# A hybrid decoder layer on eight cores: every twelfth weight panel of the second FFN multiplied as plain float32, and all high halves made by ScalarE

## The chip, the cores and the metric

One Trainium2 chip, one program on 8 cores (cores 0 to 3 are one die, 4 to 7 the other). Each core computes 64 of the 512 tokens of the output by itself; there is no exchange between cores. The metric is the device time of the slowest core in microseconds (us), lower is better.

## The reference

A decoder layer for 512 tokens of width 1024, all in float32: a first SwiGLU FFN (hidden width 2816), a mixer with a Mamba-2 branch and a sparse attention branch, a second SwiGLU FFN, and a last RMSNorm. Only the second FFN and the norm behind it are touched or spoken of here.

```python
def swiglu(x, w_gate, w_up, w_down):
    return (jax.nn.silu(x @ w_gate) * (x @ w_up)) @ w_down

x = x + 0.5 * swiglu(rms_norm(x, ffn1_norm), ffn1_w_gate, ffn1_w_up, ffn1_w_down)
x = x + hybrid_mixer(rms_norm(x, mix_norm), ...)
x = x + 0.5 * swiglu(rms_norm(x, ffn2_norm), ffn2_w_gate, ffn2_w_up, ffn2_w_down)
return rms_norm(x, final_norm)
```

## The kernel before, in words

**Precision by splitting.** TensorE multiplies float32r operands (a float32 rounded to fewer bits) in one pass. To keep more of the float32, each operand is split into a high half (the value rounded to float32r) and a low half (the value minus the high half). Weights arrive as panels of 128 x 1024 float32 (512 KB) in buffers `raw`. ScalarE makes the high half `wH` of a panel (a copy that rounds, `split_hi`), VectorE subtracts to make the low half `wL` (`split_lo`).

**The program order.** One list `STEPS` gives the order of the whole work; each engine walks it and does its part. There are 240 panels, numbered in the order of use. The second FFN has panels 174 to 239: 44 of kind `up2` and 22 of kind `down2`. It is worked in 11 units of 256 hidden columns. A unit in mid-stage takes six panels: `up2(u,0)`, `up2(u,1)`, the turn of the unit before (`uturn`), `up2(u,2)`, `up2(u,3)`, then two panels `down2(u-2, 0)` and `down2(u-2, 1)`.

**What a panel costs on TensorE.** In this stage the 64 own tokens are the stationary operand, high and low half side by side (128 columns: `aS` for up2, `hS` for down2), and the weights stream through. `own` does a panel as four matmuls of 512 columns: for each of its two blocks one with `wH` and one with `wL`.

**Between panels, per unit.** After `up2(u,3)` ScalarE copies the bank to `tm` (`evacuate`). TensorE adds the two halves of the tokens and turns them by four small matmuls with `fold2`. ScalarE takes SiLU (into `Dn`), VectorE multiplies (into `sqacc` or `rms`, the buffers of `hid2`), ScalarE makes the high half in `hS` (`high_hidden2`), VectorE the low half (`low_hidden2`). Ahead of the first evacuation of this stage VectorE must have made the reciprocal `rstd2` (shown as `rstd`), after a small product `rt` on TensorE. At the stage's end there are two turns and the final norm.

**How far the engines run ahead.** Six pairs of `wH` and `wL` form a ring. `split_ahead` lets ScalarE and VectorE go up to five panels beyond the one that TensorE is at in the list; a high half waits for TensorE to be done with the former user of its pair. Steps in `HOLD` make no splits. Weights come over SyncE's DMA queue into 23 `raw` buffers at this point: `load(p)` waits until VectorE has subtracted the panel that had the buffer before.

**The high halves in the second FFN.** Every sixth panel (`hi_on_dve`: panels 174, 180, 186 to 234, eleven of them) has its high half made by VectorE instead of ScalarE, by a `tensor_copy` on its line 973. Two semaphores count the high halves, `hi_act` and `hi_dve`.

Of the kernel before, what the change touches and what calls it, by code (L numbers as in the profile page):

```python
# [20 lines left out]
F32 = mybir.dt.float32  # L21
F32R = mybir.dt.float32r
ALU = mybir.AluOpType
ACT = mybir.ActivationFunctionType
# [43 lines left out]


LOGIT_AT, ATT_AT, TOP_ROUNDS = 11, 20, 2  # L70
MIX = [s for g in range(G) for s in [("B", g), ("C", g)] + [("x", 4 * g + j) for j in range(4)]]
CONVS = [s for s in MIX if s[0] != "C"]

# [91 lines left out]
PANEL, AUX, N_PANELS, N_AUX = {}, {}, 0, 0  # L165
# [6 lines left out]
TOK0, FFN2 = PANEL[("tok", CH - 1)], PANEL[("up2", 0, 0)]  # L172


def product(step):

    kind = step[0]
    if kind == "down1":
        return (kind, step[1] // 3)
    if kind in ("own", "up2"):  # L180
        return (kind, step[1])
    if kind in WIDE:
        return (kind, step[2])
    return step
# [26 lines left out]
SPLIT_OF, SPLIT_BEFORE, _slots, _last = [], [], deque(range(SPLIT_A)), {}  # L211
for _n in range(N_PANELS):
    if _n == MIX_FREE + SPLIT_A:
        _slots.extendleft(range(SPL - 1, SPLIT_A - 1, -1))
    SPLIT_OF.append(_slots[0])
    SPLIT_BEFORE.append(_last.get(_slots[0]))
    _last[_slots[0]] = _n
    _slots.rotate(-1)


def split_ahead(done):
# [6 lines left out]
SLOT_OF, BEFORE, FREED, _slots, _last, _new = [], [], [], deque(), {}, 0  # L228
# [15 lines left out]
FIRST_WINDOW = FREED.index(MIX[-1])  # L244
LAP = [SLOT_OF[:n].count(SLOT_OF[n]) for n in range(N_PANELS)]


def hi_on_dve(p):

    return p >= FFN2 and p % 6 == 0  # L250


HI_COUNT = []
for _n in range(N_PANELS):
    HI_COUNT.append(1 + sum(hi_on_dve(q) == hi_on_dve(_n) for q in range(_n)))

WIDTH = [SLOT] * N_PANELS
for _s in STEPS:
# [51 lines left out]
def build_layer(nc, x, w, const, outT):  # L310
    ctx = ExitStack()
    with ctx:
# [10 lines left out]
        raw = [sb(f"raw{i}", [SLOT]) for i in range(RAW_SLOTS[0][0])]  # L323
        wH = [sb(f"wH{i}", [SLOT], F32R) for i in range(SPLIT_A)]
# [115 lines left out]
        def sem(name):  # L440
            return ent(nc.semaphore(name))

        raw_ready = [sem(f"raw_ready{i}") for i in range(len(FREED))]
        hi_act, hi_dve, lo_done, panel_done, aux_done, tok_done = [sem(n) for n in (
            "hi_act", "hi_dve", "lo_done", "panel_done", "aux_done", "tok_done")]
        x_loaded = [sem(f"x_loaded{i}") for i in range(4)]
        gains_loaded, const_loaded, const_made = sem("gains_loaded"), sem("const_loaded"), sem("const_made")
        ahi_done, alo_done, sq_done, sqacc_done, x_done = [sem(n) for n in (
# [41 lines left out]
                eng.wait_ge(panel_done, PANEL[step] + panels_of(step))  # L490

        def wait_lo(eng, p):
            eng.wait_ge(lo_done, p + 1)

        def wait_hi(eng, p):
            eng.wait_ge(hi_dve if hi_on_dve(p) else hi_act, HI_COUNT[p])

        def wait_slot(eng, p):

            eng.wait_ge(raw_ready[SLOT_OF[p]], (LAP[p] + 1) * 16)  # L500
            if SPLIT_BEFORE[p] is not None:
                eng.wait_ge(panel_done, SPLIT_BEFORE[p] + 1)
            elif p >= MIX_FREE:

                eng.wait_ge(panel_done, MIX_FREE)
# [39 lines left out]
        @block.sync  # L545
        def _(sp):
            def load(p):
                if BEFORE[p] is not None:

                    wait_lo(sp, BEFORE[p])  # L550
                elif FREED[SLOT_OF[p]] == MIX[-1] and (SLOT_OF[p] - FIRST_WINDOW) // 2 < KD // 2 - 1:

                    sp.wait_ge(window_used, (SLOT_OF[p] - FIRST_WINDOW) // 2 + 1)
                elif FREED[SLOT_OF[p]]:

                    wait_product(sp, FREED[SLOT_OF[p]])
                sp.dma_start(raw[SLOT_OF[p]][:, 0:WIDTH[p]], w[p, :, 0:WIDTH[p]]).then_inc(raw_ready[SLOT_OF[p]], 16)

            for k in range(4):
                sp.dma_start(xT[:, 2 * k:2 * k + 2], x[:, 2 * k:2 * k + 2]).then_inc(x_loaded[k], 16)  # L560
                if k in (0, 2):
                    load(k // 2)
            for p in range(2, N_PANELS):
                load(p)
            for c in range(2):
                sp.wait_ge(out_ready, c + 1)
                sp.dma_start(outT[:, 4 * c:4 * c + 4], x3[:, 4 * c:4 * c + 4]).then_inc(out_sent, 16)
            sp.wait_ge(out_sent, 32)
# [121 lines left out]
        def _(act):  # L690
            A = nc.scalar.activation
            state = {"split": 0}

            def split_hi(upto):

                while state["split"] < upto:
                    p = state["split"]
                    state["split"] += 1
                    if not hi_on_dve(p):
                        wait_slot(act, p)  # L700
                        A(wH[SPLIT_OF[p]][:, 0:WIDTH[p]], raw[SLOT_OF[p]][:, 0:WIDTH[p]], ACT.Copy).then_inc(hi_act, 1)  # L701

            def silu_before(i):

# [83 lines left out]
            for step in STEPS:  # L788
# [22 lines left out]
                elif kind == "down1" and step[1] % 3 == 2:  # L811
                    n = step[1] // 3
# [20 lines left out]
                elif kind == "turn":  # L833
# [5 lines left out]
                    elif u[0] == "q":  # L839
                        b = REP * int(u[1])  # L840
# [5 lines left out]
                    else:  # L846
                        b = (KD if u[1] == "a" else 0) + 4 * int(u[2])
# [11 lines left out]
                elif kind in ("B", "x"):  # L859
                    n = CONVS.index(step)  # L860
# [46 lines left out]
                elif kind == "ptr":  # L907
                    b = step[1]
# [4 lines left out]
                elif kind == "pv":  # L913
# [3 lines left out]
                    for half in range(2):  # L917
                        rows, cols = slice(half * HD, half * HD + HD), slice(half * OWN, half * OWN + OWN)
                        ins = A(oS[rows, 4 * c:4 * c + 4, 0:OWN], src[rows, :, cols], ACT.Copy)
# [8 lines left out]
                elif kind == "oturn":  # L928
# [3 lines left out]
                    if c == 1:  # L932

                        act.wait_ge(x2_done, 2)
                        for half in range(2):
                            ins = A(squares[:, :, half], x2[:, 0:KD], ACT.Square)
# [23 lines left out]
        def _(dve):  # L960
            V = nc.vector
# [4 lines left out]
            def split_lo(upto):  # L966

                while state["split"] < upto:
                    p = state["split"]
                    state["split"] += 1  # L970
                    if hi_on_dve(p):
                        wait_slot(dve, p)
                        V.tensor_copy(wH[SPLIT_OF[p]][:, 0:WIDTH[p]], raw[SLOT_OF[p]][:, 0:WIDTH[p]]).then_inc(hi_dve, 1)  # L973
                    wait_hi(dve, p)
                    V.tensor_tensor(wL[SPLIT_OF[p]][:, 0:WIDTH[p]], raw[SLOT_OF[p]][:, 0:WIDTH[p]],  # L975
                                    wH[SPLIT_OF[p]][:, 0:WIDTH[p]].bitcast(F32), ALU.subtract).then_inc(lo_done, 1)
# [140 lines left out]
            for step in STEPS:  # L1117
# [18 lines left out]
                elif kind == "down1" and step[1] % 3 == 2:  # L1136
                    n = step[1] // 3
# [74 lines left out]
                elif kind in ("B", "x"):  # L1212
                    n = CONVS.index(step)
# [14 lines left out]
                elif kind == "xtr":  # L1228

                    k = step[1]  # L1230
# [27 lines left out]
                elif kind == "y":  # L1258
# [6 lines left out]
                    for half in range(2):  # L1265
                        rows, cols = slice(half * HD, half * HD + HD), slice(half * OWN, half * OWN + OWN)
# [89 lines left out]
        def _(pe):  # L1356
# [39 lines left out]
            def own(step, halves, k, k_last):  # L1396

                p, out = PANEL[step], out_of(step)[:]
                wait_lo(pe, p)
                for b in range(2):  # L1400
                    cols = slice(b * UNIT, (b + 1) * UNIT)
                    mm(out, halves[:, 2 * k + b], wH[SPLIT_OF[p]][:, cols], start=k == 0 and b == 0, stop=False)  # L1402
                    ins = mm(out, halves[:, 2 * k + b], wL[SPLIT_OF[p]][:, cols], start=False, stop=k == k_last and b == 1)  # L1403
                ins.then_inc(panel_done, 1)
# [259 lines left out]
```

## Time and profile before

| | |
|---|---|
| time, median of 3 runs | 853.83 us (853.14 to 854.0) |
| the profiled execution's own time | 852.96 us |
| its span on the slowest core (core 6) | 851.2 us |
| spans of the eight cores | 846.0 to 851.2 us |
| mean granted TensorE clock of the cores | 0.964 to 0.968 |
| busy: TensorE, VectorE, ScalarE | 785.3, 517.0, 409.3 us |

The span runs from the first to the last instruction of a core; the time holds 1.8 us more around it. Busy time is an average over stages with different limits, so the second FFN (from about 749 us to 842 us of the span) has to be read by itself. A matmul's duration in the trace includes its way through the array, so in a stream of matmuls the step from one start to the next is the cost, and it is shorter than the duration. In this trace a plain float32 matmul shows as two passes (two records), a float32r one as one.

### The profile page before, as it was taken

The numbers are of one execution on the slowest core, as the hardware profiler recorded it, in microseconds if no ns is written. First come the engines' busy times: TensorE is split into PE (matmuls) and PEld (weight loads), VectorE is DVE, ScalarE is ACT, GpSimd is POOL, SyncE is SP. The second block draws the span as 40 slices with busy tenths as digits, with TensorE's granted clock in tenths as the row PEclk, the third lists the DMA queues.
The fourth block names the chain that finished last, engine by engine and source line by source line (L and its number), as shares of the span: only waits on it lengthen the run. The fifth ranks groups of instructions, "written<-read, shape, count | busy, mean of one in ns | idle before, by whom it ended". The sixth has DMA issues, their size and how long they took to land.

```text
span 851.2 us, 9580 instructions; the slowest of 8 cores (846.0 to 851.2 us)
## 1 busy us (share of the span) xinstructions
PE 785.3 (92%) x3560; PEld 626.3 (74%) x3560; DVE 517.0 (61%) x664; ACT 409.3 (48%) x539; POOL 112.0 (13%) x134
## 2 busy tenths in 40 slices
PE   2999999999999999999998988979889989879995
PEld 1788888888888888888876766857778767667664
DVE  2743333333333333344868999878657677889994
ACT  3632222222222222224426655677568666677773
POOL 3122222212222000001400110210020030000000
PEclk9899999999999999999999999989999998989998
DMA  7332233222222223323534355444324879999950
GB/s 222 105 123 80 95 99 99 99 99 85 89 93 82 98 94 96 104 67 119 171 103 147 128 163 158 150 144 148 125 99 152 271 232 336 334 322 339 328 182 13
DMA packets 35806, 127.54 MB, mean 150 GB/s; under 512 B 4192, under 2 KB 4512, under 8 KB 35760
## 3 DMA queue, kind: packets, MB, share of 16 engines
q1 hardware_dynamic: 35424, 126.80, 45.3%
q8 instruction: 29, 0.48, 0.2%
q0 software_dynamic: 192, 0.11, 0.2%
q14 instruction: 17, 0.14, 0.1%
q10 hardware_dynamic: 144, 0.02, 0.0%
HBM read 126.64 MB, written 0.26 MB: 149 GB/s over the span
## 4 chain that ended last, share of the span: by engine, by line
PE 61%; DVE 27%; ACT 5%; issue 4%; DMA 2%; SPq 0%; POOL 0%; ACTq 0%; DVEq 0%
PE bank L1379 17%; PE bank L1380 17%; PE bank L1381 17%; DVE wL L975 15%; ACT wH L701 3%; DVE yc L1010 2%; PE bank L1402 2%; PE bank L1403 2%; DMA raw<-w 2%; DVE score L996 1%; DVE top L995 1%; PE bank L1489 1%; PE bank L1563 1%; PE bank L1556 1%; DVE wH L973 1%
## 5 line engine op out<-in xcount | busy, mean ns | idle before, releaser
L975 DVE TENSOR_TENSOR wL<-raw,wH 128x1024 fp32r<-128x1024 f32 (+2 forms) x240 | 293.1, 1242 | 212.4 <-ACT wH L701 211.1
L701 ACT ACTIVATE wH<-raw 128x1024 fp32r<-128x1024 f32 (+2 forms) x229 | 230.8, 1037 | 76.4 <-PE bank L1381 62.1
L1379 PE MATMUL bank<-aH,wH 128*128 128x512 f32 (+1 forms) x568 | 230.5, 406 | 21.9 <-DVE wL L975 16.1
L1380 PE MATMUL bank<-aL,wH 128*128 128x512 f32 (+1 forms) x568 | 225.3, 397 | 0.0
L1381 PE MATMUL bank<-aH,wL 128*128 128x512 f32 (+1 forms) x568 | 225.3, 397 | 0.0
L1379 PEld LDWEIGHTS bank<-aH,wH 128*128 128x128 f32 x568 | 110.0, 194 | 51.6 <-DVE wL L975 10.5
L1380 PEld LDWEIGHTS bank<-aL,wH 128*128 128x128 f32 x568 | 109.9, 193 | 26.2 <-issue 2.2
L1381 PEld LDWEIGHTS bank<-aH,wL 128*128 128x128 f32 x568 | 109.7, 193 | 25.2
L1402 PE MATMUL bank<-wH,aS 128*128 128x512 f32 x176 | 74.2, 422 | 4.4 <-issue 2.8
L1403 PE MATMUL bank<-wL,aS 128*128 128x512 f32 x176 | 71.6, 407 | 0.0
L1380 PE MATMUL bank<-hL,wH 128*128 128x512 f32 x176 | 69.8, 396 | 0.0
L1379 PE MATMUL bank<-hH,wH 128*128 128x512 f32 x176 | 69.8, 396 | 0.0
L1381 PE MATMUL bank<-hH,wL 128*128 128x512 f32 x176 | 69.8, 396 | 0.0
L765 ACT ACTIVATE hH<-hid 128x512 fp32r<-128x512 f32 x22 | 13.9, 632 | 113.2 <-POOL hid L617 113.2
L617 POOL TENSOR_TENSOR hid<-gate_a,up_s 128x512 f32<-128x512 f32 x22 | 28.4, 1291 | 188.3 <-DVE up_s L981 160.3
L1402 PEld LDWEIGHTS bank<-wH,aS 128*128 128x128 f32 x176 | 34.5, 196 | 17.1 <-issue 10.2
L1489 PEld LDWEIGHTS bank<-fold,tm 128*128 128x128 f32 x240 | 32.2, 199 | 12.2 <-issue 10.1
L761 ACT ACTIVATE gate_a<-gate_s 128x512 f32<-128x512 f32 x22 | 13.9, 632 | 56.3 <-DVE gate_s L981 56.3
L1403 PEld LDWEIGHTS bank<-wL,aS 128*128 128x128 f32 x176 | 34.6, 197 | 6.8
L981 DVE TENSOR_TENSOR up_s<-bank,rstd 128x512 f32<-128x512 f32 x22 | 15.2, 691 | 40.2 <-PE bank L1381 40.2
L1489 PE MATMUL bank<-fold,tm 128*128 128x64 f32 (+1 forms) x240 | 31.7, 278 | 8.3 <-ACT tm L755 8.2
L1380 PEld LDWEIGHTS bank<-hL,wH 128*128 128x128 f32 x176 | 33.1, 188 | 8.1
(256 smaller groups left out, 877.3 us busy)
## 6 DMA issues: line engine op xcount, KB each, us to landing
raw<-w SPq DMA_DIRECT2D x221, 512.0 KB, 4.4
raw<-w SPq DMA_DIRECT2D x16, 448.0 KB, 3.1
xT<-xT_in SPq DMA_DIRECT2D x4, 512.0 KB, 12.6
raw<-w SPq DMA_DIRECT2D x2, 444.0 KB, 3.0
raw<-w SPq DMA_DIRECT2D x1, 296.0 KB, 2.5
outT<-xsk SPq DMA_DIRECT2D x2, 128.0 KB, 1.8
convc<-convc POOLq DMA_DIRECT2D x1, 60.0 KB, 8.3
gains<-gains ACTq DMA_DIRECT2D x1, 16.0 KB, 6.2
```

Source lines behind the costliest of these rows:

```text
L617: gp.tensor_tensor(hid[:], gate_a[:], up_s[:], ALU.mult).then_inc(hid_done, 1)
L701: A(wH[SPLIT_OF[p]][:, 0:WIDTH[p]], raw[SLOT_OF[p]][:, 0:WIDTH[p]], ACT.Copy).then_inc(hi_act, 1)
L761: A(gate_a[:], gate_s[:], ACT.Silu).then_inc(silu_done, 1)
L975: V.tensor_tensor(wL[SPLIT_OF[p]][:, 0:WIDTH[p]], raw[SLOT_OF[p]][:, 0:WIDTH[p]], wH[SPLIT_OF[p]][:, 0:WIDTH[p]].bitcast(F32), ALU.subtrac ...
L981: return V.tensor_tensor(dst, out_of(step)[:, 0:cols.stop - cols.start], rstd[:, cols], ALU.mult)
L1010: chain.link(STT(y, xp[n % 2][:, k:k + T], convc[:, blk, k:k + 1], y, ALU.mult, ALU.add))
L1379: mm(out, h, rh(b), start=first and b == 0, stop=False)
L1380: mm(out, h, rl_(b), start=False, stop=False)
L1381: ins = mm(out, l, rh(b), start=False, stop=last and b == blocks - 1)
L1402: mm(out, halves[:, 2 * k + b], wH[SPLIT_OF[p]][:, cols], start=k == 0 and b == 0, stop=False)
L1403: ins = mm(out, halves[:, 2 * k + b], wL[SPLIT_OF[p]][:, cols], start=False, stop=k == k_last and b == 1)
L1489: ins = mm(out[:, j * w_:(j + 1) * w_], tm[n % TM_RING][:, j * P:(j + 1) * P], fold, start=True, stop=True)
```

## The change

Panels 180, 192, 204, 216 and 228 (`whole`: in the second FFN and a multiple of 12) are not split. `own` multiplies their two blocks straight from `raw` as plain float32, with the stationary operand read as float32 too. The six other panels whose high half VectorE made (174, 186, 198, 210, 222, 234) get it from ScalarE like the rest. A whole panel takes no pair of the ring, and its `raw` buffer comes free when TensorE is done with it. The two semaphores of the high halves become one, and the counts skip whole panels.

```diff
+WHOLE_EVERY = 12
+def whole(p):
+    return p >= FFN2 and p % WHOLE_EVERY == 0
...
+    if whole(_n):
+        SPLIT_OF.append(None)
+        SPLIT_BEFORE.append(None)
+        continue
     SPLIT_OF.append(_slots[0])
...
-def hi_on_dve(p):
-    return p >= FFN2 and p % 6 == 0
...
@@ sync: load(p)
-                if BEFORE[p] is not None:
+                if BEFORE[p] is not None and whole(BEFORE[p]):
+                    sp.wait_ge(panel_done, BEFORE[p] + 1)
+                elif BEFORE[p] is not None:
                     wait_lo(sp, BEFORE[p])
@@ scalar: split_hi
-                    if not hi_on_dve(p):
-                        wait_slot(act, p)
-                        A(wH[...], raw[...], ACT.Copy).then_inc(hi_act, 1)
+                    if whole(p):
+                        continue
+                    wait_slot(act, p)
+                    A(wH[...], raw[...], ACT.Copy).then_inc(hi_done, 1)
@@ vector: split_lo
-                    if hi_on_dve(p):
-                        wait_slot(dve, p)
-                        V.tensor_copy(wH[...], raw[...]).then_inc(hi_dve, 1)
+                    if whole(p):
+                        continue
                     wait_hi(dve, p)
@@ tensor: own
-                wait_lo(pe, p)
+                if whole(p):
+                    pe.wait_ge(raw_ready[SLOT_OF[p]], (LAP[p] + 1) * 16)
+                else:
+                    wait_lo(pe, p)
                 for b in range(2):
                     cols = slice(b * UNIT, (b + 1) * UNIT)
+                    if whole(p):
+                        ins = mm(out, halves[:, 2 * k + b].bitcast(F32), raw[SLOT_OF[p]][:, cols],
+                                 start=k == 0 and b == 0, stop=k == k_last and b == 1)
+                        continue
                     mm(out, halves[:, 2 * k + b], wH[SPLIT_OF[p]][:, cols], start=k == 0 and b == 0, stop=False)
                     ins = mm(out, halves[:, 2 * k + b], wL[SPLIT_OF[p]][:, cols], start=False, stop=...)
```

How it moves the work on VectorE, at the start of the second FFN (the numbers behind `raw`, `wH` and `wL` are buffers; `raw_163` holds panel 180, `raw_171` panel 186). Before:

```order
L975 TENSOR_TENSOR wL_58<-raw_161,wH_54 128x1024
L975 TENSOR_TENSOR wL_59<-raw_50,wH_55 128x1024
L975 TENSOR_TENSOR wL_60<-raw_162,wH_56 128x1024
L973 CAST wH_109<-raw_163 128x1024
L975 TENSOR_TENSOR wL_111<-raw_163,wH_109 128x1024
L975 TENSOR_TENSOR wL_112<-raw_177,wH_110 128x1024
L975 TENSOR_TENSOR wL_57<-raw_178,wH_53 128x1024
L1328 RECIPROCAL rstd_83<-rms_82 128x1
```

And of the change:

```order
L980 TENSOR_TENSOR wL_58<-raw_161,wH_54 128x1024
L980 TENSOR_TENSOR wL_59<-raw_50,wH_55 128x1024
L980 TENSOR_TENSOR wL_60<-raw_162,wH_56 128x1024
L980 TENSOR_TENSOR wL_111<-raw_177,wH_109 128x1024
L980 TENSOR_TENSOR wL_112<-raw_178,wH_110 128x1024
L1333 RECIPROCAL rstd_83<-rms_82 128x1
```

The copy and the subtraction of panel 180 are gone from in front of the reciprocal.

On ScalarE, one unit in mid-stage, from the SiLU of `uturn(3)` to that of `uturn(4)` (`raw_176` holds panel 197, `raw_52` panel 198, `raw_49` panel 199, `raw_161` panel 200). Before:

```order
L949 ACTIVATE Dn_141<-bank 128x128
L701 ACTIVATE wH_54<-raw_167 128x1024
L701 ACTIVATE wH_55<-raw_51 128x1024
L755 ACTIVATE tm_126<-bank,rstd_83 128x512
L769 ACTIVATE hS<-sqacc 128x2x64
L701 ACTIVATE wH_56<-raw_176 128x1024
L701 ACTIVATE wH_110<-raw_49 128x1024
L701 ACTIVATE wH_53<-raw_161 128x1024
L949 ACTIVATE Dn_142<-bank 128x128
```

And of the change:

```order
L955 ACTIVATE Dn_141<-bank 128x128
L707 ACTIVATE wH_110<-raw_167 128x1024
L707 ACTIVATE wH_53<-raw_51 128x1024
L761 ACTIVATE tm_126<-bank,rstd_83 128x512
L775 ACTIVATE hS<-sqacc 128x2x64
L707 ACTIVATE wH_54<-raw_176 128x1024
L707 ACTIVATE wH_55<-raw_52 128x1024
L707 ACTIVATE wH_56<-raw_49 128x1024
L707 ACTIVATE wH_109<-raw_161 128x1024
L955 ACTIVATE Dn_142<-bank 128x128
```

This unit has six high halves in place of five; in the next one (with panel 204, a whole one) there are five as before.

## Rows read from the trace of the kernel before

**Rows 1.** The page: the span, VectorE's busy time, DMA issues of SyncE.

```profile
span 851.2 us, 9580 instructions; the slowest of 8 cores (846.0 to 851.2 us)
DVE 2743333333333333344868999878657677889994
raw<-w SPq DMA_DIRECT2D x221, 512.0 KB, 4.4
```

**Rows 2.** Windows: PE, PEld, DVE, ACT, POOL busy us (count), granted clock, DMA share, GB/s.

```profile
780.00:800.00 20.00, 18.86 (x83) 13.31 (x83) 19.90 (x24) 15.10 (x21) 0.00 (x0) 0.97 0.98 335
800.00:820.00 20.00, 18.66 (x85) 13.00 (x84) 19.93 (x23) 15.00 (x20) 0.00 (x0) 1.00 0.97 326
820.00:840.00 20.00, 15.73 (x68) 11.46 (x68) 16.88 (x22) 12.05 (x19) 0.00 (x0) 0.95 0.02 9
```

**Rows 3.** Timeline: start, duration, VectorE over one unit.

```profile
788.65 0.68 DVE L973 CAST wH<-raw 128x1024 fp32r<-128x1024 f32 x1
789.37 3.50 DVE L975 TENSOR_TENSOR wL<-raw,wH 128x1024 fp32r<-128x1024 f32 x3
792.79 0.28 DVE L1333 TENSOR_TENSOR sqacc<-bank,Dn 128x128 f32<-128x128 f32 x1
792.99 3.48 DVE L975 TENSOR_TENSOR wL<-raw,wH 128x1024 fp32r<-128x1024 f32 x3
796.59 0.69 DVE L973 CAST wH<-raw 128x1024 fp32r<-128x1024 f32 x1
```

**Rows 4.** Timeline: ScalarE over the same unit (in brackets the idle time before).

```profile
788.64 2.00 ACT L701 ACTIVATE wH<-raw 128x1024 fp32r<-128x1024 f32 x2
790.54 0.68 ACT L755 ACTIVATE tm<-bank,rstd 128x512 f32<-128x512 f32 x1
793.10 0.31 ACT L769 ACTIVATE hS<-sqacc 128x128 fp32r<-128x128 f32 x1 [1.89 <-DVE sqacc L1333]
793.32 2.94 ACT L701 ACTIVATE wH<-raw 128x1024 fp32r<-128x1024 f32 x3
```

**Rows 5.** Timeline: TensorE, ten matmuls in a row, a turn, a wait.

```profile
757.22 0.40 PE L1402 MATMUL bank<-wH,aS 128*128 128x512 f32 x1
759.31 0.39 PE L1403 MATMUL bank<-wL,aS 128*128 128x512 f32 x1
787.43 1.00 PE L1489 MATMUL bank<-fold,tm 128*128 128x64 f32 x8
788.24 0.48 PE L1402 MATMUL bank<-wH,aS 128*128 128x512 f32 x1
790.75 0.47 PE L1402 MATMUL bank<-wH,hS 128*128 128x512 f32 x1 [0.41 <-DVE wL L975]
```

**Rows 6.** Plain float32 matmuls of 512 columns: timeline, and the clock there.

```profile
712.14 2.79 PE L1531 MATMUL bank<-xw,Btok 128*128 128x512 f32 x6
712.63 0.19 PEld L1531 LDWEIGHTS bank<-xw,Btok 128*128 128x128 f32 x1 [0.24 <-issue]
713.92 0.19 PEld L1531 LDWEIGHTS bank<-xw,Btok 128*128 128x128 f32 x1 [0.24 <-issue]
713.00:714.00 1.00, 1.00 (x4) 0.46 (x3) 1.00 (x2) 0.20 (x1) 0.00 (x0) 1.00 1.22 385
```

**Rows 7.** Timeline: the start of the second FFN.

```profile
747.48 0.41 DVE L1316 TENSOR_TENSOR zs<-bank,xo 128x256 f32<-128x256 f32 x1
760.13 0.15 DVE L1328 RECIPROCAL rstd<-rms 128x1 f32<-128x1 f32 x1
761.15 1.07 PE L1489 MATMUL bank<-fold,tm 128*128 128x64 f32 x8 [1.46 <-ACT tm L755]
```

**Rows 8.** Timeline: the end of the second FFN, and the window of 838 to 840.

```profile
836.36 0.29 DVE L1068 TENSOR_TENSOR hS<-rms,hS 128x128 fp32r<-128x128 f32 x1
836.70 0.50 PE L1402 MATMUL bank<-wH,hS 128*128 128x512 f32 x1 [3.28 <-DVE hS L1068]
842.11 2.02 PE L1489 MATMUL bank<-fold,tm 128*128 128x64 f32 x16
838.00:840.00 2.00, 2.00 (x6) 1.59 (x5) 0.00 (x0) 0.69 (x2) 0.00 (x0) 0.50 0.00 0
```

**Rows 9.** Windows: a stretch of the first FFN, and one of the second.

```profile
40.00:60.00 20.00, 20.00 (x87) 1.00 0.31 105
780.00:782.00 2.00, 2.00 (x12) 1.78 (x12) 1.97 (x4) 1.56 (x4) 0.00 (x0) 0.81 0.91 326
```

More of the change, by code:

```diff
@@ L218 @@
     _slots.rotate(-1)
+SPLIT_COUNT = [sum(not whole(q) for q in range(_n + 1)) for _n in range(N_PANELS)]
 def split_ahead(done):
@@ L245 @@
 LAP = [SLOT_OF[:n].count(SLOT_OF[n]) for n in range(N_PANELS)]
-def hi_on_dve(p):
-    return p >= FFN2 and p % 6 == 0
-HI_COUNT = []
-for _n in range(N_PANELS):
-    HI_COUNT.append(1 + sum(hi_on_dve(q) == hi_on_dve(_n) for q in range(_n)))
 WIDTH = [SLOT] * N_PANELS
@@ L443, in build_layer @@
         raw_ready = [sem(f"raw_ready{i}") for i in range(len(FREED))]
-        hi_act, hi_dve, lo_done, panel_done, aux_done, tok_done = [sem(n) for n in (
-            "hi_act", "hi_dve", "lo_done", "panel_done", "aux_done", "tok_done")]
+        hi_done, lo_done, panel_done, aux_done, tok_done = [sem(n) for n in (
+            "hi_done", "lo_done", "panel_done", "aux_done", "tok_done")]
         x_loaded = [sem(f"x_loaded{i}") for i in range(4)]
@@ L492, in wait_lo @@
         def wait_lo(eng, p):
-            eng.wait_ge(lo_done, p + 1)
+            eng.wait_ge(lo_done, SPLIT_COUNT[p])
         def wait_hi(eng, p):
-            eng.wait_ge(hi_dve if hi_on_dve(p) else hi_act, HI_COUNT[p])
+            eng.wait_ge(hi_done, SPLIT_COUNT[p])
         def wait_slot(eng, p):
@@ L698, in split_hi @@
                     state["split"] += 1
-                    if not hi_on_dve(p):
-                        wait_slot(act, p)
-                        A(wH[SPLIT_OF[p]][:, 0:WIDTH[p]], raw[SLOT_OF[p]][:, 0:WIDTH[p]], ACT.Copy).then_inc(hi_act, 1)
+                    if whole(p):
+                        continue
+                    wait_slot(act, p)
+                    A(wH[SPLIT_OF[p]][:, 0:WIDTH[p]], raw[SLOT_OF[p]][:, 0:WIDTH[p]], ACT.Copy).then_inc(hi_done, 1)
             def silu_before(i):
@@ L970, in split_lo @@
                     state["split"] += 1
-                    if hi_on_dve(p):
-                        wait_slot(dve, p)
-                        V.tensor_copy(wH[SPLIT_OF[p]][:, 0:WIDTH[p]], raw[SLOT_OF[p]][:, 0:WIDTH[p]]).then_inc(hi_dve, 1)
+                    if whole(p):
+                        continue
                     wait_hi(dve, p)
```

## The prediction

> **What bounds the kernel now.** I first read the busy tenths of the page [rows 1]: VectorE is at 9 tenths or more in the last slices before the end, where the second FFN lies. Then the windows [rows 2]: between 780 and 820 us VectorE is busy 19.90 and 19.93 of 20 us, TensorE 18.86 and 18.66, ScalarE 15.10 and 15.00, and the DMA engines 0.97 to 0.98 of the time at 326 to 335 GB/s. Three resources look full, so the timeline must tell which one sets the pace. VectorE's unit of six panels [rows 3] has no idle time: a copy `wH` costs 0.72 us (788.65 to 789.37), three `wL` cost 3.42 (789.37 to 792.79) or 3.40, so 1.14 each, a small operation 0.20 (792.79 to 792.99). The sum 0.72 + 3.42 + 0.20 + 3.40 + 0.20 is 7.94 us, exactly the distance of the two copies (788.65 to 796.59). TensorE waits 0.41 us for `wL` [rows 5], and ScalarE waits 1.89 us for VectorE in each unit [rows 4]. So VectorE sets 7.94 us per unit. TensorE's busy time deceives: a matmul counts 0.40 us but ten of them start within 757.22 to 759.31 [rows 5], 0.232 us apart. A panel of four is 0.93 us, a turn with its slower first matmul behind it about 0.90 (787.43 to 788.24, and 0.48 against 0.40), so a unit of six panels and a turn needs 6.5 us of TensorE.
>
> The DMA engines are full, but not the bound: from 820 us on nearly nothing moves (0.02, 9 GB/s) [rows 2], so the last of the panels has landed by about 820, while VectorE subtracts until 836.36 [rows 8]. The buffers hold a lead of some 14 us at the end.
>
> **The change, part by part.**
>
> *VectorE.* Eleven copies and five subtractions go: 11 x 0.72 + 5 x 1.14 = 13.6 us [rows 3]. Twelve panels cost it 15.88 us now, and 11 x 1.14 + 4 x 0.20 = 13.3 us after.
>
> *ScalarE.* It gets six more copies and loses none (the five whole panels were VectorE's). One costs 0.97 us (three in 2.94, two in 2.00) [rows 4]. Per twelve panels it has 11 x 0.97 = 10.7, and twice an evacuation (about 0.6 by distance), a SiLU and a high half (about 0.2 each): 12.7 us. That is below 13.3, but only if its waits shrink.
>
> *TensorE.* Plain float32 doesn't come with these operands in the trace. The nearest row is as near as can be, 512 moving columns on a full array at granted clock 1.00 [rows 6]: six passes for three matmuls, with the weight loads of the second and fifth at 712.63 and 713.92, three steps of 0.43 us. A block is one plain matmul of two passes, so a whole panel is 4 x 0.43 = 1.72 us against 0.93: 0.79 more, 3.9 us in five. Bounds: not under 0.93 per panel (there are as many passes as now), and not over 4 x 0.59 = 2.4, if no pass overlapped the next (six passes in 2.79 with a last one of 0.59 exclude that nearly). I take 1.72. Per twelve panels TensorE needs 11 x 0.93 + 1.72 + 2 x 0.90 = 13.8 us.
>
> So the demands after the change are TensorE 13.8, VectorE 13.3, ScalarE 12.7 per twelve panels, against 15.88 now. The bound moves from VectorE to TensorE, and what VectorE saves is not what the kernel saves.
>
> The Trainium skill ("FP8 and Floating Point Precision", TensorE Precision Notes) says that true float32 takes four passes of the array. By it one block would cost four steps of 0.232, 0.93 us, against 0.86 by the row; the sum would be 0.7 us worse over five panels. The trace shows two records per matmul, each 0.43 us from the next, so I go by the row.
>
> *The start.* The copy of panel 174 stood in front of the operation that ends the mixer, `zs` at 747.48 [rows 7]; that comes 0.7 us earlier. ScalarE makes this copy at the price of one more in a run of eight, which pushes an evacuation by under 1 us to about the time at which TensorE ends its stream; I cost that at nothing, 0.2 us if not. Then the copy and the subtraction of panel 180 leave the place in front of the reciprocal (760.13): 0.72 + 1.14 more, so it comes 2.6 us earlier, at 757.6. TensorE's first turn waited 1.46 us for it at 761.15. It is then limited by TensorE itself: 761.15 - 1.46 - 0.7 + 0.79 = 759.8 us.
>
> *The long middle.* From that turn TensorE has 59 panels, 55 split and 4 whole, and 11 turns: 55 x 0.93 + 4 x 1.72 + 11 x 0.90 = 67.9 us, so 827.7 if nothing holds it. I followed the order of ScalarE over a unit against this: after the SiLU two high halves, the evacuation, the high half of `hS`, then four or three high halves. Each is made two or more panels ahead of its use, the SiLU comes when its turn is done, and some 0.6 us per unit is over. The whole panel stands in the unit in which ScalarE has six copies, so TensorE's long unit (7.3 us) meets ScalarE's long one (about 6.9).
>
> *The end.* After panel 233 TensorE has 234, a turn and 235 (2.8 us), while `hS` of the ninth unit needs an evacuation, a high half, two `wH`, one `wL` and the low half: 0.6 + 0.2 + 1.9 + 1.14 + 0.3 = 4.2 us and the hand-overs. I expect TensorE idle for 1.8 us in place of 3.28 [rows 8]: its stream ends at 829.5 us, against 842.11 now. That is 12.6 us.
>
> *What I take off.* TensorE's clock begins to matter. After the idle 3.28 us it stands at 0.50 (1.2 GHz) between 838 and 840 [rows 8], and the 16 matmuls from 836.70 to 842.11 take 5.41 us in place of 16 x 0.232 = 3.7: one such stretch costs 1.7 us. So far one in the middle was free, as VectorE was late anyway. I allow for one more than in my sum, 1.7 us, and 0.9 us for first matmuls after a wait. That leaves 10.0 us.
>
> *Transfers.* Twelve panels of 0.524 MB at 330 GB/s take 19 us, longer than any engine's 13.8. The lead of the buffers pays for it: the last high half would be made at about 824 us and its panel is there by 820, so 4 us of lead remain. A whole panel gives its buffer back when TensorE is done (panel 180 at about 759.8 us, later than VectorE's subtraction did), but the DMA engines have work queued all the while, and I cost it at nothing. If the cover were gone it would show up one for one beyond those 4 us.
>
> The sum is made against the profiled 852.96 us, which is 0.87 below the median: 852.96 - 10.0 + 0.87 = 843.8 us.
>
> **The rivals.**
>
> *ScalarE and VectorE hold each other (0.17).* ScalarE waits 1.89 us per unit for VectorE's product [rows 4]. For this speaks that it has only 1.1 us over in twelve panels; against it, that VectorE comes to that product sooner as it has less in front. If 0.8 to 1.4 us of the wait stays, ScalarE needs 14.3 to 15.5 per twelve panels and over 4.5 such groups 2.3 to 7.7 us of the gain are lost: 846 to 851.5 us.
>
> *The same, on the other side (0.03).* If the whole 1.89 us stays, ScalarE needs 12.7 + 3.8 = 16.5 per twelve panels, more than 15.88: 4.5 x 0.6 = 2.8 us slower, 856.6 us. It turns slower from 1.6 us of wait per unit on.
>
> *TensorE's clock falls through the whole stage (0.03).* The windows show 0.81 at 780 to 782 [rows 9] while this stage was less dense than it will be. At 0.81 for the whole stream, 67.9 us become 83.8, which ends 15.9 us later than my sum: 852.96 - 10.0 + 15.9 + 0.87 = 859.7 us; from 0.87 on it decides. Against it: in the first FFN 87 matmuls per 20 us run at 1.00 [rows 9], denser than anything here, on all cores. The Trainium skill ("TensorE: Matmul & The Clock Gate", Part 1) states this rule, 13/16 of the clock once three cores of a die run dense matmuls. By that rule the first FFN would show 0.81; the trace differs.
>
> *The lead of the transfers runs out (0.07).* If a core's last panels land 4 to 8 us later relative to need, the gain is 3 to 6 us: 847.5 to 850.5.
>
> *Nothing is lost (0.06).* Without the 2.6 us taken off: 840 to 841.5 us. *The gain is eaten by several small waits (0.04):* within 0.2% of 853.8, 852.1 to 855.5, about what a measurement of this kernel can tell from no change.
>
> **How the numbers follow.** The forecast, TensorE as the new bound, has 0.60, and its own range is 841.5 to 846.5. The predicted time is 843.8 us. The range of 840.8 to 849.5 takes in the forecast, most of the case without loss, and the nearer parts of the rivals of ScalarE and the transfers. Faster by over 0.2%: 0.60 + 0.17 + 0.07 + 0.06 = 0.90. Within 0.2%: 0.04. Slower: 0.03 + 0.03 = 0.06.
>
> **What would show it.** VectorE has no copies `wH` and 235 `wL` in all, ScalarE 235 `wH`. The plain matmuls on `raw` show 20 passes, 0.43 us apart. Twelve panels in mid-stage take 13.8 to 14.3 us. TensorE's idle time ahead of `wL` goes, VectorE has idle time ahead of `wH` or of the product, ScalarE's wait of 1.89 us falls below 0.8. The first turn starts at about 759.8, and the last matmul of the stream is over at 829 to 832. Wrong it would be if the plain pass is not 0.43 us with these operands, if ScalarE's wait stays, if the granted clock sinks below 0.9 over the stage, or if a transfer ends late.

## The result, and the profile after

The changed kernel takes 842.34 us, the median of 4 runs (841.26 to 843.4), beside 853.74 us for the kernel before (4 runs, 853.14 to 854.0). The ratio is 0.9866 with a 95% interval of 0.984 to 0.9893: 11.4 us less, where the forecast was 10.0 less. The profiled execution took 841.26 us; its slowest core is core 4. Now and then an execution falls into a slower state, in which one die shows a lower clock and a longer span; this came once each among those of the experiment without whole panels (885.38 us) and of the repeated change (892.81 us), and both are left out of what follows.

The page of the changed kernel, to be read against [rows 1] (section 5's columns: busy us and mean ns, then the idle time before):

```profile
span 839.5 us, 9565 instructions; the slowest of 8 cores (835.5 to 839.5 us)
...
L980 DVE TENSOR_TENSOR wL<-raw,wH 128x1024 fp32r<-128x1024 f32 (+2 forms) x235 | 288.3, 1246 | 214.6 <-ACT wH L707 213.6
L707 ACT ACTIVATE wH<-raw 128x1024 fp32r<-128x1024 f32 (+2 forms) x235 | 236.8, 1039 | 79.6 <-PE bank L1386 63.0
```

235 of 240 panels are split, and every high half is ScalarE's. The windows of the second FFN on core 4 answer to [rows 2] (PE, PEld, DVE, ACT, POOL busy, granted clock, DMA share, GB/s):

```profile
760.00:780.00 20.00, 20.00 (x99) 15.99 (x98) 18.54 (x22) 19.41 (x27) 0.00 (x0) 1.00 0.98 305
780.00:800.00 20.00, 20.00 (x97) 16.04 (x96) 20.00 (x23) 18.13 (x26) 0.00 (x0) 1.00 0.99 343
800.00:820.00 20.00, 20.00 (x94) 15.41 (x92) 19.40 (x23) 18.15 (x25) 0.00 (x0) 1.00 1.01 339
```

TensorE is now the one without a gap: 20.00 of 20 us in three windows, where it had 18.86 and 18.66 of 20 in two. ScalarE went from 15 to 18 and more. VectorE's 20.00 at 780 to 800 shows again that a busy share names no bound; the timelines do. TensorE on core 4, over one pair of units (start, duration, a long unit from 784.43 and a short one from 791.69):

```profile
784.43 1.00 PE L1502 MATMUL bank<-fold,tm 128*128 128x64 f32 x8
...
787.20 1.88 PE L1412 MATMUL bank<-raw,hS 128*128 128x512 f32 x4
788.51 0.80 PE L1415 MATMUL bank<-wH,hS 128*128 128x512 f32 x1
789.14 0.40 PE L1416 MATMUL bank<-wL,hS 128*128 128x512 f32 x1
...
791.69 1.00 PE L1502 MATMUL bank<-fold,tm 128*128 128x64 f32 x8
...
798.16 1.00 PE L1502 MATMUL bank<-fold,tm 128*128 128x64 f32 x8
```

The two units take 7.26 and 6.47 us, 13.73 per twelve panels. No row of TensorE between 756 and 824 has an idle time in brackets. From 787.20 (the first pass on `raw`) to the second matmul of the next panel at 789.14 lie four plain passes and one split matmul of 0.232: (1.94 - 0.23) / 4 = 0.427 us a pass. VectorE and ScalarE over the same stretch, which answer to [rows 3, 4]:

```profile
786.98 0.28 DVE L1338 TENSOR_TENSOR sqacc<-bank,Dn 128x128 f32<-128x128 f32 x1
787.18 3.48 DVE L980 TENSOR_TENSOR wL<-raw,wH 128x1024 fp32r<-128x1024 f32 x3
790.58 0.28 DVE L1073 TENSOR_TENSOR hS<-sqacc,hS 128x128 fp32r<-128x128 f32 x1
```

```profile
787.54 0.68 ACT L761 ACTIVATE tm<-bank,rstd 128x512 f32<-128x512 f32 x1
788.11 0.31 ACT L775 ACTIVATE hS<-sqacc 128x128 fp32r<-128x128 f32 x1
788.31 3.90 ACT L707 ACTIVATE wH<-raw 128x1024 fp32r<-128x1024 f32 x4
792.73 0.28 ACT L955 ACTIVATE Dn<-bank 128x128 f32<-128x128 f32 x1 [0.53 <-PE bank L1502]
```

The wait of 1.89 us in front of `hS` is gone: VectorE's product at 786.98 is done before ScalarE asks for it at 788.11. What ScalarE waits for now is TensorE's turn. The waits of core 4 from 764 to 824 us (total, times, longest), and SyncE's from 600 to 840:

```profile
ACT Dn L955 <- PE bank L1502: 3.6, 6, 0.7
...
DVE wL L980 <- ACT wH L707: 1.7, 4, 0.7
...
ACT wH L707 <- DMA raw<-w: 0.6, 2, 0.4
```

```profile
SPq L562 <- DVE wL L980: 140.8, 69, 7.5
...
SPq L562 <- PE bank L1412: 11.7, 3, 4.1
```

SyncE waits for whole panels to be multiplied before it can reuse their buffers, 11.7 us in three waits, while the DMA share stays 0.98 to 1.01. The last panel lands at 820.5 us in the mean of the eight cores, against 819.9 before; how much of these 0.6 us comes from the waits isn't shown. The start and the end on core 4, which answer to [rows 7, 8]:

```profile
747.78 0.42 DVE L1321 TENSOR_TENSOR zs<-bank,xo 128x256 f32<-128x256 f32 x1
...
758.59 0.15 DVE L1333 RECIPROCAL rstd<-rms 128x1 f32<-128x1 f32 x1
```

```profile
760.63 1.00 PE L1502 MATMUL bank<-fold,tm 128*128 128x64 f32 x8
...
826.63 0.50 PE L1415 MATMUL bank<-wH,hS 128*128 128x512 f32 x1 [1.58 <-DVE hS L1073]
...
830.46 2.00 PE L1502 MATMUL bank<-fold,tm 128*128 128x64 f32 x16
```

```profile
828.00:830.00 2.00, 2.00 (x11) 1.00 0.00 0
```

The last window is TensorE's alone (busy, granted clock). The idle time before the last unit is 1.58 us in place of 3.28, and the 16 matmuls behind it take 3.83 us at a granted clock of 1.00 in place of 5.41 at 0.50.

**A yardstick.** The end of the mixer, `zs`, falls on another time on each core: 743.1 to 747.8 us here, 743.1 to 748.1 before. The time of the slowest core carries this scatter; the stretch from the first turn to the last one (`x16`) doesn't. On core 4 it is 830.46 - 760.63 = 69.8 us. Before it was 80.0 us on six cores and 81.0 on cores 6 and 7. Below, "the stretch" is this one, "a pair" is two units (twelve panels), and "the tenth turn" counts the first one as one.

### The profile page after: what moved, and what is told of

Its sections match the earlier page's. It is cut to its first block, busy times and chain, and to the rows that moved or that the text cites. A ratio compares the mean times of both kernels' runs of the same rounds, so it can differ in the third digit from the quotient of the medians.

```text
span 839.5 us, 9565 instructions; the slowest of 8 cores (835.5 to 839.5 us)
## 1 busy us (share of the span) xinstructions
PE 780.3 (93%) x3560; PEld 625.0 (74%) x3560; DVE 503.9 (60%) x648; ACT 413.9 (49%) x545; POOL 112.1 (13%) x134
## 4 chain that ended last, share of the span: by engine, by line
PE 69%; DVE 21%; ACT 4%; issue 3%; DMA 2%; SPq 0%; POOL 0%; ACTq 0%; DVEq 0%
PE bank L1384 17%; PE bank L1385 17%; PE bank L1386 17%; DVE wL L980 9%; PE bank L1415 5%; PE bank L1416 4%; ACT wH L707 3%; DVE yc L1015 2%; PE bank L1502 2%; DMA raw<-w 2%; DVE score L1001 1%; DVE top L1000 1%; PE bank L1412 1%; PE bank L1569 1%; PE bank L1576 1%
## 5 line engine op out<-in xcount | busy, mean ns | idle before, releaser
L980 DVE TENSOR_TENSOR wL<-raw,wH 128x1024 fp32r<-128x1024 f32 (+2 forms) x235 | 288.3, 1246 | 214.6 <-ACT wH L707 213.6
L707 ACT ACTIVATE wH<-raw 128x1024 fp32r<-128x1024 f32 (+2 forms) x235 | 236.8, 1039 | 79.6 <-PE bank L1386 63.0
L1415 PE MATMUL bank<-wH,aS 128*128 128x512 f32 x174 | 70.0, 402 | 3.9 <-DVE wL L980 2.1
L1385 PE MATMUL bank<-hL,wH 128*128 128x512 f32 x176 | 69.8, 396 | 0.0
L1384 PE MATMUL bank<-hH,wH 128*128 128x512 f32 x176 | 69.8, 396 | 0.0
L1386 PE MATMUL bank<-hH,wL 128*128 128x512 f32 x176 | 69.8, 396 | 0.0
L1416 PE MATMUL bank<-wL,aS 128*128 128x512 f32 x174 | 68.6, 394 | 0.0
L1415 PEld LDWEIGHTS bank<-wH,aS 128*128 128x128 f32 x174 | 32.7, 188 | 11.8 <-issue 4.9
L1384 PEld LDWEIGHTS bank<-hH,wH 128*128 128x128 f32 x176 | 33.1, 188 | 8.1
L1386 PEld LDWEIGHTS bank<-hH,wL 128*128 128x128 f32 x176 | 33.1, 188 | 8.1
## 6 DMA issues: line engine op xcount, KB each, us to landing
xT<-xT_in SPq DMA_DIRECT2D x4, 512.0 KB, 10.9
```

What stands on the lines that cost most here:

```text
L1384: mm(out, h, rh(b), start=first and b == 0, stop=False)
L1385: mm(out, h, rl_(b), start=False, stop=False)
L1386: ins = mm(out, l, rh(b), start=False, stop=last and b == blocks - 1)
```

## Experiments

Theory: TensorE's demand sets the pace (one pass of a plain matmul costs 0.43 us), and the end waits for VectorE. Rivals: ScalarE, or the transfers, hold it.

**No whole panel.** All high halves stay with ScalarE.

```
-    return p >= FFN2 and p % WHOLE_EVERY == 0
+    return False
```

> The change with no whole panel: all 66 panels of the second FFN are split, and ScalarE makes all high halves. Theory (the largest demand per twelve panels sets the pace, TensorE after the change): VectorE 12 x 1.14 + 0.8 = 14.5 us, ScalarE 13.6, TensorE 13.0, so VectorE bounds at 14.5 in place of 15.9; over some 4.9 groups of twelve that is 6.8 us, and 0.7 at the start: about 846 us. Rival (ScalarE's hand-overs with VectorE hold the stage): 13.6 us of ScalarE do not fit beside its waits, 15 us or more per twelve, 849 us or slower.

Measured: 846.35 us (4 runs, 845.04 to 848.09), ratio 0.992 (0.9901 to 0.9939). The stretch is 74.6 to 74.9 us, a pair 14.43. VectorE on core 6 has no idle time:

```profile
789.53 0.30 DVE L1338 TENSOR_TENSOR sqacc<-bank,Dn 128x128 f32<-128x128 f32 x1
789.74 3.50 DVE L980 TENSOR_TENSOR wL<-raw,wH 128x1024 fp32r<-128x1024 f32 x3
793.14 0.30 DVE L1073 TENSOR_TENSOR hS<-sqacc,hS 128x128 fp32r<-128x128 f32 x1
793.34 3.50 DVE L980 TENSOR_TENSOR wL<-raw,wH 128x1024 fp32r<-128x1024 f32 x3
796.75 0.30 DVE L1338 TENSOR_TENSOR rms<-bank,Dn 128x128 f32<-128x128 f32 x1
```

So it is still VectorE's pace, 2 x (6 x 1.14 + 2 x 0.20) = 14.5. ScalarE makes twelve high halves per pair here and keeps up, so it isn't what sets 14.4.

**Whole panels alone.** The copies of every twelfth panel (remainder 6) go back to VectorE.

```
+def hi_on_dve(p):
+    return p >= FFN2 and p % 12 == 6
...
-                    if whole(p):
+                    if whole(p) or hi_on_dve(p):
```

> The other part alone: five whole panels as in the change, but VectorE still makes the high halves of the six others (174, 186, 198, ...). Theory: TensorE 13.8 us per twelve panels, VectorE 13.3 + 0.7 = 14.0, so the pace is nearly that of the change (13.7), 1.5 us slower in all, with 0.7 more at the start: about 844.5 us. Rival (VectorE's work still sets the time): all six copies count, 4.3 us, about 846.7 us.

Measured: 844.29 us (842.68 to 846.56), ratio 0.9897 (0.9874 to 0.9919). A pair takes 13.7 us, as in the change. The stretch is 70.7 on six cores, and the 0.8 more lies behind the tenth turn: on core 1 TensorE waits 2.42 us for the low half of `hS` there, in place of 1.58. That fits VectorE's demand of 14.0 per pair, by which it falls behind a little in each. Core 7 has 72.2 and core 2 has 73.8. ScalarE on core 2:

```profile
816.30 1.06 ACT L715 ACTIVATE wH<-raw 128x1024 fp32r<-128x1024 f32 x1 [0.90 <-DMA raw<-w]
...
822.31 1.06 ACT L715 ACTIVATE wH<-raw 128x1024 fp32r<-128x1024 f32 x1 [2.65 <-DMA raw<-w]
```

The whole panels alone give nearly all of the gain. From `zs` to the last turn 93.6 us before became 87.7 with no whole panel, 83.5 here and 82.7 in the change, so 5.9, 10.1 and 10.9 us are saved. The first two can't simply be added, as both take the copies of the five whole panels off VectorE (3.6 us). The clean step is the one from this kernel to the change: six more copies, 4.3 us, leave VectorE, and 0.8 us is gained, all of it at the end. In mid-stage TensorE lets through no more. That the rows say `DMA` is the first sign against my 4 us of lead. TensorE on this core then waits 2.35 us for ScalarE's evacuation, and runs at a granted clock of 0.50 behind that.

**Every sixth panel whole.**

```
-WHOLE_EVERY = 12
+WHOLE_EVERY = 6
```

> Every sixth panel whole, eleven in all, in place of five. Theory (TensorE is the bound): per twelve panels TensorE needs 10 x 0.93 + 2 x 1.72 + 1.8 = 14.5 us in place of 13.8, over 4.9 groups 3.6 us slower than the change, about 846 us. Rival (VectorE is the bound still): six more subtractions of 1.14 us go, 6.8 us faster than the change, about 835.5 us.

Measured: 843.28 us (842.53 to 844.57), ratio 0.9884 (0.9867 to 0.9902); the stretch is 73.0 us on all eight cores, 3.2 above the change. TensorE on core 0:

```profile
785.38 1.00 PE L1502 MATMUL bank<-fold,tm 128*128 128x64 f32 x8
...
792.64 1.00 PE L1502 MATMUL bank<-fold,tm 128*128 128x64 f32 x8
```

A pair is 14.52 us, 0.79 more for one more whole panel. Four units grew from 6.46 to 7.26 us, and they make up the 3.2. VectorE and ScalarE have less to do than in the change, so only TensorE can be the cause. The total stayed under the 846 of the theory and rose by less than the stretch; `zs` came at 741.7 to 747.1 us in the profiled execution, and the total carries that scatter.

**A cheaper whole panel.** Only the first of its two blocks is multiplied.

```
+                        if b:
+                            continue
```

> The change, but TensorE multiplies only the first of the two blocks of a whole panel; the second block is left out of the computation. Theory: TensorE needs 11 x 0.93 + 0.86 + 1.8 = 12.9 us per twelve panels, VectorE's 13.3 becomes the bound, 0.4 us less per group and up to 1 us more at the start: about 839.5 us. Rival (VectorE and ScalarE together set the pace already): no change against 842.3 us.

Measured: 843.46 us (842.85 to 844.47), ratio 0.9885 (0.9866 to 0.9904). The total missed the theory. In mid-stage it held: the first pairs take 12.9 us, TensorE's demand, the later ones 13.3, VectorE's, and the tenth turn comes 56.4 us after the first, against 58.5 in the change (core 4). Then the tail gives it back; the stretch is 69.1 to 72.9. Core 5, ScalarE, TensorE and a window (columns as above, all engines):

```profile
815.29 1.06 ACT L707 ACTIVATE wH<-raw 128x1024 fp32r<-128x1024 f32 x1 [0.75 <-DMA raw<-w]
...
816.94 1.06 ACT L707 ACTIVATE wH<-raw 128x1024 fp32r<-128x1024 f32 x1 [0.59 <-DMA raw<-w]
```

```profile
820.71 1.28 PE L1504 MATMUL bank<-fold,tm 128*128 128x64 f32 x8 [3.42 <-ACT tm L761]
```

```profile
822.00:824.00 2.00, 1.81 (x4) 0.89 (x4) 2.00 (x2) 0.82 (x2) 0.00 (x0) 0.50 0.00 0
```

ScalarE waits six times for panels, 3.2 us in all; its evacuation into `tm` stands behind those copies, and TensorE waits 3.42 us for it and runs on at 0.50. So once TensorE no longer limits, the transfers do, in the last two units.

**The end in another order.** VectorE makes the low half of the ninth unit's `hS` ahead of the subtractions of the last two panels, and not behind them.

```
-                if step not in HOLD:
+                if step == ("down2", FU - 3, 0):
+                    low_hidden2(FU - 2)
+                    split_lo(N_PANELS - 1)
+                elif step not in HOLD:
...
-                elif kind == "down2" and step[1] < FU - 2 and step[2] == 0:
+                elif kind == "down2" and step[1] < FU - 3 and step[2] == 0:
```

> The change, and at the end of the stage VectorE makes the low half of hS of the ninth unit ahead of the subtractions of panels 238 and 239, and the product of the tenth unit between these two. Theory (TensorE waits 1.58 us at its last but three panels for that low half, behind two subtractions): the wait falls to a few tenths, 1.3 us less, from the first turn to the last 68.5 us in place of 69.8, ratio about 0.985. Rival (the last panels' transfers set the end): the wait goes over to the subtractions, under 0.5 us less.

Measured: 840.78 us (839.51 to 841.81), ratio 0.9848 (0.9832 to 0.9863). The change once more on the same chip gave 840.83 us and 0.9853 (0.9831 to 0.9874), so the totals show no gain. The stretch does: 68.2 us on six cores in place of 69.8. Core 7, VectorE, then TensorE:

```profile
824.72 0.29 DVE L1073 TENSOR_TENSOR hS<-rms,hS 128x128 fp32r<-128x128 f32 x1
```

```profile
824.64 1.08 PE L1505 MATMUL bank<-fold,tm 128*128 128x64 f32 x8
825.52 0.48 PE L1418 MATMUL bank<-wH,hS 128*128 128x512 f32 x1
```

`hS` is there while the turn still runs, and TensorE goes on without idle time. The 1.58 us at the end of the change was this wait. Core 1 has 71.3: its ScalarE waited 2.7 us for three transfers, its TensorE 1.78 us for ScalarE, and the granted clock was at 0.50 behind that.

The change repeated, on the chip of these runs:

> The changed kernel once more, beside the next two on the same chip. All theories: as in its first measurement, a ratio of about 0.987 to the kernel before, 842 us.

Measured: 840.83 us (4 runs, 840.21 to 842.98), ratio as above; the stretch is 69.8 on four cores and 70.0 to 70.9 on the others.

**Four whole panels** (180, 196, 212, 228), with the end of the kernel above.

```
-    return p >= FFN2 and p % WHOLE_EVERY == 0
+    return p in (180, 196, 212, 228)
```

> The end order of the run before, and four whole panels (180, 196, 212, 228) in place of five. Theory (largest demand per twelve panels): TensorE 12 x 0.93 + 0.75 x 0.79 + 1.8 = 13.6, VectorE 11.25 x 1.14 + 0.8 = 13.6, against 13.7 now: 0.5 to 0.8 us less than the run before, ratio about 0.9842. Rival (two engines with equal load wait for each other, as units with six split panels come in threes): no gain, or up to 1 us slower than the run before.

Measured: 839.09 us (838.49 to 840.73), ratio 0.9832 (0.9816 to 0.9847), the lowest median of those that compute everything, though the interval overlaps the one above. The stretch is 67.9 to 68.0 on five cores, 0.2 below the kernel above: of 0.79 us less work for TensorE 0.56 isn't turned into time. Core 0, VectorE, then TensorE:

```profile
771.70 1.21 DVE L980 TENSOR_TENSOR wL<-raw,wH 128x1024 fp32r<-128x1024 f32 x1
```

```profile
772.75 0.39 PE L1419 MATMUL bank<-wL,aS 128*128 128x512 f32 x1
773.06 0.47 PE L1418 MATMUL bank<-wH,aS 128*128 128x512 f32 x1
```

The step of 0.31 us and the one behind it (0.31), in place of 0.23, follow a subtraction that ends at 772.91: TensorE waits for VectorE here, too shortly to show in brackets. The same comes at 806.8, and at 822.8 for the low half of `hS`: 0.16, 0.17 and 0.23 us, together the 0.56. This is the rival of this run, at its lower end. Cores 7, 4 and 5 have 68.3, 69.0 and 68.8. Waits of core 4, 764 to 824:

```profile
ACT wH L707 <- DMA raw<-w: 2.0, 4, 0.8
PE bank L1505 <- ACT tm L761: 1.2, 1, 1.2
```

**The same with half of each late panel transferred.**

```
+                n = WIDTH[p] // 2 if p >= FFN2 + 8 and BEFORE[p] is not None and BEFORE[p] >= 150 else WIDTH[p]
```

> The kernel with four whole panels and the new end order, and from panel 182 on only the first half of each weight panel is transferred (56 panels with half the bytes, the engines' work unchanged). Theory (transfers cost only the cores on which ScalarE waited for them, 1 us on three cores of eight, 0 on the others): every core takes 67.9 us from the first turn to the last, and the time falls by 0 to 1 us against 839.1. Rival (the transfers slow all cores, by the memory ports or by the buffers' release): all cores under 67 us, 837.5 us or less.

Measured: 838.88 us (838.27 to 840.72), ratio 0.9833 (0.9815 to 0.9851); the stretch is 67.9 to 68.0 on all eight cores. So the transfers cost the four-panel kernel 0.9 to 1.0 us on two cores, 0.4 on one and the other five nothing.

**One block, half transfers.** The cheap whole panel again, with the same cut of transfers.

> The run in which TensorE multiplies one block of a whole panel, and from panel 182 on only the first half of each weight panel is transferred (the rest of the buffer keeps what was there; 56 panels with half the bytes, all engines' work unchanged). Theory (in that run ScalarE waited six times for transfers from 812 us on, the lead of the buffers being used up, and TensorE then fell to half clock): the waits go, from the first turn to the last 68 us or less in place of 69.1 to 72.9, and all cores alike: about 839.5 us. Rival (ScalarE and VectorE hold each other at the end): no change, 843.5 us.

Measured: 841.73 us (841.32 to 841.8), ratio 0.9859 (0.9844 to 0.9873). No wait for a transfer is left, and the stretch is 70.3 on seven cores and 71.6 on one, in place of 69.1 to 72.9: the transfers were the cause of most of the spread. But 68 or less was expected, and two cores of the run with whole transfers were faster than 70.3. TensorE on core 5:

```profile
823.93 0.50 PE L1418 MATMUL bank<-wH,hS 128*128 128x512 f32 x1 [2.69 <-DVE hS L1074]
```

With TensorE faster, VectorE is late at the end again, as in [rows 8], and the clock falls to 0.50 with it, on all eight cores; on core 0 it stays there some 3 us longer, which is the 71.6.

**One more copy on ScalarE** per twelve panels, into a low half that is overwritten later.

```
+                    if p >= FFN2 and p % 12 == 6:
+                        A(wL[SPLIT_OF[p]][:, 0:WIDTH[p]], raw[SLOT_OF[p]][:, 0:WIDTH[p]], ACT.Copy)
```

> The change, and ScalarE makes one more copy of 0.97 us per twelve panels (panels 174, 186, 198 and so on are also copied into the buffer of their low half, which VectorE overwrites). Theory (TensorE's 13.7 us per twelve panels are the bound): ScalarE's 12.7 become 13.7, which just fits: 69.8 to 70.5 us from the first turn to the last, about 842.5 us. Rival (ScalarE and VectorE hold each other and set the pace): all five copies of the stretch count, 4.4 us, 74 us for the stretch, about 846.5 us.

Measured: 844.04 us (842.74 to 845.5), ratio 0.9889 (0.9871 to 0.9908); the stretch is 70.6 on six cores, a pair is 13.7 as before. ScalarE on core 0:

```profile
786.62 1.05 ACT L708 ACTIVATE wL<-raw 128x1024 fp32r<-128x1024 f32 x1
```

0.95 us more work per pair would have been 4 us or more over the stretch if ScalarE had set the pace. It cost 0.8, nearly all of it in the first unit (4.4 us in place of 3.7), where ScalarE has no time over. So ScalarE doesn't set the pace in mid-stage. The total rose by 2 to 3 us, more than the stretch; that part isn't explained, and the intervals overlap.

## Why the prediction came out as it did

The mechanism was right; one step failed, and two allowances were too high.

*VectorE's saving isn't the kernel's.* VectorE has 13.6 us less to do, and 10.9 came out between `zs` and the last turn. The last six copies, 4.3 us of VectorE's time, gave 0.8.

*TensorE as the new bound, 13.8 us per twelve panels.* Measured 13.73, with no idle time from 756 to 824 on core 4; one whole panel more costs 0.79 per pair as worked out. VectorE's 13.3 shows itself once a block is left out.

*The plain pass, 0.43 us by [rows 6].* Measured 0.427, two records a block, so 0.854 us. The Trainium skill ("FP8 and Floating Point Precision", TensorE Precision Notes) counts four passes for true float32. The trace agrees: 0.854 us at 2.4 GHz are 2050 cycles, four times 512. What was too high, 0.93 us by the page, was the price put on each of the four, the 0.232 us of a float32r matmul.

*The start.* I put the first turn 13.0 us behind `zs` (759.8 - 746.8) and it came 12.85 behind it; before it was 13.7. The reciprocal comes 10.81 us behind `zs` in place of 12.65: 1.84 less, for 0.72 + 1.14 = 1.86.

*Middle and end.* Sum 67.9 + 1.8 = 69.7 us for the stretch, measured 69.8, with 1.58 of idle time for the 1.8.

*What I took off, 2.6 us.* This is the term that was mis-sized; the runs show 0 in its place. No further stretch at 0.50 came: on core 4 the granted clock is 1.00 up to the end of the last unit. The 0.9 us for first matmuls after a wait had no waits to stand on. Against this, 1.0 us of my 12.6 was core 6's own. Its stretch before was 81.0, while six cores had 80.0. TensorE there (busy, granted clock, DMA share, GB/s, in the kernel before):

```profile
764.00:766.00 2.00, 2.00 (x6) 0.50 1.00 279
```

This is behind the 1.46 us wait of [rows 7], on cores 6 and 7 only. So the stretch at 0.50 in the middle was not free, as the prediction has it; it cost these two cores 1.0 us. The plain sum is 0.7 (`zs` sooner) + 10.9 = 11.6 us, and 11.4 was measured. The two errors, 2.6 too little and 1.0 too much, ran against each other, so that 843.8 came within 1.5 us of 842.34 is in part luck. `zs` sooner by 0.7 can't be shown on one core in a scatter of 5 us; the mean over the eight cores moved by 0.8.

*The transfers, the step that failed.* I took "its panel is there by 820" from a mean over 820 to 840, and that was a misreading. The last load on core 6 before (SyncE's row, then the time from issue to landing), and the same of the change on core 4:

```profile
806.50 0.33 SPq L557 DMA_DIRECT2D raw<-w  x1
raw<-w SPq DMA_DIRECT2D x1, 512.0 KB, 16.6
```

```profile
805.43 1.05 SPq L562 DMA_DIRECT2D raw<-w  x1
raw<-w SPq DMA_DIRECT2D x1, 512.0 KB, 17.8
```

So the last panel landed at 823.1 before and at 823.3 in the change, where its high half is made at 823.88: 0.6 us of lead, not 4. Nor is the last panel the tightest one. Panels land one by one, twelve in 19 us, and the engines now use twelve in 13.7. So the lead shrinks from panel to panel, from 13.7 us for panel 205 to nothing for 235, 236 and 237 on core 4. There ScalarE waits 0.6 us in all; core 0 waits 1.5 in three waits, core 3 0.9. On core 0 TensorE waits 0.58 us for ScalarE behind them, and its stretch is 70.4. So it cost 0.6 us at most in this execution, 1.0 in the repeated one, and about 3.1 on single cores of two other kernels (the wait and the clock at 0.50 behind it). The rival's mechanism was there, at a fraction of its 3 to 6 us.

*The rivals.* ScalarE and VectorE holding each other: excluded in mid-stage by the extra copy. The clock at 0.81 through the stage: not so, but not absent. Cores 6 and 7 show it (TensorE's windows on core 6, with 0.90 and 0.93 in the ones beside them):

```profile
768.00:770.00 2.00, 2.00 (x7) 0.81 0.96 311
770.00:772.00 2.00, 2.00 (x6) 0.81 0.94 309
```

Their stretches are 70.7 and 70.6 us, 0.8 to 0.9 above core 4's. The kernel before has such windows from 778 to 782 on the same two cores [rows 9], where VectorE was late anyway and it cost nothing. The Trainium skill ("TensorE: Matmul & The Clock Gate", Part 1) puts a whole die at 13/16 for as long as three of its cores run dense matmuls. Here two cores of a die had it for some 6 us, and six had 1.00 all through the stretch: the trace differs.

Left open: which cores the clock and the transfers will touch in a given run (they move from core to core), and what decides whether a wait of 1.5 to 2.4 us brings the clock down.

## What to carry to other kernels

Add up each engine's demand over one period before and after; the largest after sets the new pace, and what an engine saves beyond the next one's demand is lost (13.3, 13.7, 14.4 and 14.5 us came out within 0.1 of such sums). Take a landing from issue and time to landing, not from the mean of a window, and work out by how much the lead of the transfers shrinks with each panel. And compare a stretch between two marks on all cores: the slowest core's total hid steps of 1 us that the stretch showed to 0.1.

## What the runs showed of the hardware

TensorE's granted clock after an idle time inside the dense stream. After 3.28 us (before), 2.97 us (no whole panel) and 2.6 to 2.7 us (one block, half transfers) it fell to 0.50, 1.2 GHz, behind it, on all eight cores each time. After the 1.58 us at the end of the change it stayed at 1.00, 2.4 GHz, on all eight. Between these the length of the wait alone doesn't decide: behind 1.46 us at the first turn of the kernel before, cores 6 and 7 fell to 0.50 and cores 0, 1, 2 and 5 didn't; 1.78 us brought 0.50 (end in another order, core 1), and 2.42 us didn't (whole panels alone, core 1). Where it does fall it costs about as much as the wait: at the end, 1.7 us less of waiting gave back 1.7 us and 1.6 more in the 16 matmuls behind it (5.41 to 3.83).

For a block of 512 columns, a plain float32 matmul costs TensorE 0.854 us against 0.464 for the two split matmuls. Per panel of two blocks that is 0.78 us more on TensorE, for 0.97 us less on ScalarE and 1.14 less on VectorE.

Panels of 512 KB queued on one engine's queue landed one by one, about 1.6 us apart, at 305 to 343 GB/s, 16.6 to 17.8 us behind their issue at the end of the stage.
